# The first token tile and half of the first output weights, split while the attention ends

## The chip, the core and the metric

One core of a Trainium2 chip runs the kernel. The metric is the device time of one execution in microseconds; lower is better. Engines are named as the profile names them: PE is TensorE (its weight loads are PEld), DVE is VectorE, ACT is ScalarE, POOL is GpSimd, SP is the sync engine, whose queue issues most DMAs.

## What is computed

One layer of an encoder on 1024 tokens of 1024 features, all in float32:

```
h = rmsnorm(x, g1);  aq, ak, av, bq, bk, bv, cu = split(h @ w_in)
o_a = neighbourhood_attention(aq, ak, av)        # 4 heads,  256 columns
o_b = sliding_window_gqa(bq, bk, bv)             # 8 heads,  512 columns
o_c = multiscale_pool(cu, pool_w) * pool_scale   #           256 columns
x = x + concat(o_a, o_b, o_c) @ w_out            # the output projection
x = x + hierarchical_moe(rmsnorm(x, g2), ...)    # 32 experts, two for each token
out = rmsnorm(x, final_g)
```

## The kernel before

Each engine has its own program, written out by hand. The order of work on an engine is the order of its program, and engines wait for one another by semaphores alone.

Products that need float32 accuracy on TensorE are made of three products on split operands: an operand is cast to a high part (`fp32r`), and the low part is the operand less its high part. The output projection does so. The concatenated attention output lies transposed in `oT` (128 features x 8 feature tiles x 1024 tokens). For each of 8 token tiles `t`, `oThi[t]` and `oTlo[t]` are the two parts, 128x1024 each, made by `oT_high` (a cast on ACT, L1233) and `oT_low` (a subtraction on DVE, L1538). The weights come in two halves `n` of 512 columns, each in 8 slices `k` of 128x512: `load_wo` brings a raw slice to `woraw`, `wo_high` casts it to `wohi` (ACT, L1195) and `wo_low` subtracts to `wolo` (DVE, L1533). For the second half POOL makes both parts (L2026, L2028). `out_proj(n, t)` on PE (L877 to L879) runs over `k` and makes three products for each: high by high, low weight by high, high weight by low. It waits for `oTlo[t]`, and for `t = 0` at each `k` for `wolo[n][k]`. The residual tiles `xres` are added by `residual` on DVE (L1551).

Before it stands the attention: 8 steps of the neighbourhood attention, then 16 of the sliding window, two to a token tile. For a step, PE makes scores, DVE adds the bias and takes the maximum (L1507), ACT takes the exponential (L1178), DVE the reciprocal of the sum (L1514), POOL or DVE normalise (L2011, L1523), PE transposes the result in chunks of 128 columns (L812), DVE or ACT copies a chunk out of PSUM (`evacuate_chunk`, L492), PE multiplies by the values (L836), and ACT copies the finished token tile to `oT` (`o_evacuate`, L1190). The engines walk through a list of 104 ticks, `ticks`, and do in each what the plan puts there. The last step has number 23; its first chunk is evacuated by DVE in tick 99, its second by ACT in tick 100. The pooling's sums are made on POOL during the input projection and the first attention (16 operations, counted by `pool_step`); in tick 98 (`NU + POOL_LAG`) PE multiplies them by `pool_w` (`pooled`, L842) and ACT scales the four results into `oT` (L1214, counted by `pool_out`).

The end of the attention in the programs before:

- ACT, with the last chunk: it waits for all transposes, casts weight slices 0 and 1; then the last `o_evacuate`; then waits for `pool_out` and `o_out`, `oT_high(0)`, slices 2 to 7, `oT_high` of tiles 1 to 7.
- DVE, after the last evacuation: `wo_low` of slice 0, `oT_low(0)`, slices 1 to 7, `oT_low` of tiles 1 to 7, then the residuals.
- POOL: after its last normalisation it waits for all `oTlo`, then splits the second half's slices.
- SP: raw slices 0 to 3 after the first attention; then a wait for the last `o_evacuate` (`o_out`), slices 4 to 7 (two of them as two DMAs each), `xres` of tiles 0 and 1, and on to the second half.

Memory is shared by hand. Raw slices 4 to 7 lie at `V`, where the value rows `vtok` of the attention lie, which are read to its end; all of the second half's raw slices use the same four places. `TMP` holds the pooling's sums `pa` and `pb`, and later `x1T`, two tiles of transposed x1 for the router, first written by `x1T_take(0, 0)` on DVE (L1564). `wohi[0]` and `wolo[0]` lie over the attention's probabilities, so a slice may only be written when the step that used its place has been transposed.

Of the kernel before, what the change touches and what calls it, by code (L numbers as in the profile page):

```python
# [24 lines left out]
ALU = mybir.AluOpType  # L25
ACT = mybir.ActivationFunctionType
F32 = mybir.dt.float32
# [5 lines left out]
P = 128  # L33
# [3 lines left out]
KT = D // P  # L37
# [28 lines left out]
LAST_QUERIES = (5, 8)  # L66
SLOPES = tuple(2.0 ** -(h + 1) for h in range(SWA_HEADS))
POOL_LAG = 2
POOL_OPS = 16
PE_TILES = (1, 2, 4, 6)  # L70
SUM_TILES = (0, 3, 5, 7)
# [53 lines left out]
def encoder(nc, x, norm1_g, w_in, nat_win, swa_sink, pool_w, pool_scale, w_out, norm2_g,  # L125
            rg_w, rg_b, re_w, re_b, e_gate, e_up, e_down, final_g,
            c_sq, c_colmask, c_rowmask, c_alibi, c_iedge, c_misc, c_dest, out):
    steps, ticks = attention_plan()
# [5 lines left out]
    with ExitStack() as ctx:  # L134
# [5 lines left out]
        def at(name, shape, dt, off):  # L140
            return nc.alloc_sbuf_tensor_at(name, shape, dt, offset=base + int(off))
# [78 lines left out]
        wohi = [at(f"wohi{n}", [P, KT, 512], F32R, H + 32 * KB * (1 - n)) for n in range(2)]  # L220
        wolo = [at(f"wolo{n}", [P, KT, 512], F32R, H + 32 * KB * (1 - n) + 16 * KB) for n in range(2)]

        woraw = [at(f"woraw{i}", [P, 512], F32, TD + 15 * KB + 2048 * i if i < 4 else V + 2048 * (i - 4)) for i in range(8)]
        xres = [at(f"xres{i}", [P, 512], F32, V + 8192 + 2048 * i) for i in range(2)]
        x1 = at("x1", [P, TT, D], F32, TD)
        h2 = [at(f"h2{i}", [P, D], F32, CU + 4096 * i) for i in range(2)]
# [269 lines left out]
        def _(sp):  # L496
# [46 lines left out]
            def load_wo(n, k):  # L543
                c = n * KT + k
                if c >= 8:

                    sp.wait_ge(wolo_done[(c - 4) // KT], (c - 4) % KT + 1)
                cols = slice(n * 512, (n + 1) * 512)
                dst = woraw[wo_buf(c)]
                if 2 <= k < 6:  # L550

                    for g in range(2):
                        r0 = 256 + (4 * g + k - 2) * HD
                        sp.dma_start(dst[g * HD:(g + 1) * HD, :], w_out[0, r0:r0 + HD, cols]).then_inc(wo_in[wo_buf(c)], 16)
                else:
                    sp.dma_start(dst[:], w_out[0, k * P:(k + 1) * P, cols]).then_inc(wo_in[wo_buf(c)], 32)

            def load_xres(g):
                n, t = g // TT, g % TT
                if g >= 2:  # L560
                    sp.wait_ge(x1_done, g - 1)
                sp.dma_start(xres[g % 2][:], x[0, t * P:(t + 1) * P, n * 512:(n + 1) * 512]).then_inc(xr_in[g % 2], 16)

            sp.wait_ge(bias_done, 4 * NA_STEPS)
            for k in range(4):
                load_wo(0, k)
            sp.wait_ge(o_out, len(o_steps))
            for k in range(4, KT):
                load_wo(0, k)
            load_xres(0)  # L570
            load_xres(1)
            for k in range(4):
# [528 lines left out]
        def _(act):  # L1101
# [90 lines left out]
            def wo_high(n, k):  # L1192
                c = n * KT + k
                act.wait_ge(wo_in[wo_buf(c)], 32 * max(c // 4, 1))
                nc.scalar.copy(wohi[n][:, k, :], woraw[wo_buf(c)][:]).then_inc(wohi_done[n], 1)  # L1195

            pending = []
            for u, tick in enumerate(ticks):
                if u < NU:
                    exponentials(u)  # L1200
                if u in LAST_QUERIES:
                    projected(*PROJ[2 * MT - 2 + LAST_QUERIES.index(u)])
                g = u - 4 * NA_STEPS - 1
                if g in range(SWA_KV):

                    act.wait_ge(bias_done, 4 * NA_STEPS)
                    act.wait_ge(score_done, 4 * NA_STEPS)
                    nc.scalar.copy(khi[:, g, :], kb[:, g, :]).then_inc(khi_done, 1)
                if u == NU + POOL_LAG:
                    act.wait_ge(const_in, 16 * 10)  # L1210
                    for i in range(2):
                        for n in range(2):
                            act.wait_ge(pool_mm, 2 * i + n + 1)
                            nc.scalar.mul(oT[:, 6 + i, n * 512:(n + 1) * 512], ps[:, 2 * i + n, :],  # L1214
                                          pscale[:, i:i + 1]).then_inc(pool_out, 1)
                for s in pending:
                    o_evacuate(s)
                pending = []
                for kind, s, c in tick:
                    if kind == "T" and not by_vector(chunk_no[(s, c)]):  # L1220
                        evacuate_chunk(act, nc.scalar.copy, pt_a, s, c)
                    if kind == "T" and chunk_no[(s, c)] == len(chunk_no) - 1:

                        act.wait_ge(tr_done, len(chunk_no))
                        wo_high(0, 0)
                        wo_high(0, 1)
                    if kind == "V" and c == last_chunk[s]:
                        pending.append(s)
            for s in pending:
# [2 lines left out]
            def oT_high(t):  # L1232
                nc.scalar.copy(oThi[t][:], oT[:, :, t * P:(t + 1) * P]).then_inc(oThi_done, 1)  # L1233

            act.wait_ge(pool_out, 4)
            act.wait_ge(o_out, len(o_steps))
            oT_high(0)
            for k in range(2, KT):
                wo_high(0, k)
            for t in range(1, TT):  # L1240
                oT_high(t)

# [138 lines left out]
        def _(dve):  # L1381
# [130 lines left out]
            def reciprocal(u):  # L1512
                dve.wait_ge(exp_done, u + 1)
                nc.vector.reciprocal(esum[:, u:u + 1], esum[:, u:u + 1]).then_inc(recip_done, 1)  # L1514

            for u, tick in enumerate(ticks):
                if u < NU:
                    bias_and_max(u)
                if 0 <= u - 1 < NU:
                    reciprocal(u - 1)  # L1520
                    if norm_by_vector(u - 1):
                        dve.wait_ge(recip_done, u)
                        nc.vector.tensor_scalar(pbuf(u - 1), pbuf(u - 1), esum[:, u - 1:u], None, ALU.mult).then_inc(norm_v, 1)  # L1523
                if u in LAST_QUERIES:
                    queries_low(2 * MT - 2 + LAST_QUERIES.index(u))
                for kind, s, c in tick:
                    if kind == "T" and by_vector(chunk_no[(s, c)]):
                        evacuate_chunk(dve, nc.vector.tensor_copy, pt_v, s, c)
# [8 lines left out]
                dve.wait_ge(oThi_done, t + 1)  # L1537
                nc.vector.tensor_tensor(oTlo[t][:], oT[:, :, t * P:(t + 1) * P], oThi[t][:].bitcast(F32), ALU.subtract).then_inc(oTlo_done, 1)  # L1538

            for k in range(KT):  # L1540
                wo_low(0, k)
                if k == 0:
                    oT_low(0)
            for t in range(1, TT):
                oT_low(t)

# [136 lines left out]
            dve.wait_ge(g_in, 32)  # L1683
            for g in range(TT):
                residual(g)
            x1T_take(0, 0)
            for t in range(TT - 1):
                residual(TT + t)
                if t >= 1:
                    take_logits(t - 1)  # L1690
                if t == TG:
                    dve.wait_ge(wolo_done[1], KT)
                    choose_group(0)
                if t == TG + 1:
                    choose_second(0)
                    tile_hots(0)
                if t == TG + 2:
                    rows_of(0)
                normalise2(t)
                x1T_take(t + 1, 0)  # L1700
                if t == TG:
                    choose_first(0)
                if t == TG + 1:
                    step(v.tensor_reduce(rs[:, 18, :], rt2[:, 0:TG, :].rearrange("p t e -> p e t"), AX_X, ALU.add))
# [209 lines left out]
        def _(pool):  # L1914
# [104 lines left out]
                        gp.tensor_tensor(klo[:, g, :], kb[:, g, :], khi[:, g, :].bitcast(F32), ALU.subtract).then_inc(klo_done, 1)  # L2019


            pool.wait_ge(oTlo_done, TT)
            for k in range(KT):
                c = KT + k
# [129 lines left out]
```

## Time and profile before

| what | value |
|---|---|
| time, median of 3 runs | 783.02 us (781.76 to 783.30) |
| span of the profiled execution | 779.9 us |
| PE busy | 733.6 us (94%) |
| DVE, ACT, POOL busy | 67%, 54%, 42% of the span |
| attention, about | 173 to 321 us |
| output projection and router, about | 324 to 455 us |
| experts, about | 455 to 750 us |

The table says where the stages lie; the busy shares are averages over stages with different limits. What a change in one stage is worth is read from the waits of that stage. The profile gives no time of the profiled execution but its span; the median stands 3.1 us above it.

### The profile page before, as it was taken

The numbers are of one execution on the slowest core, as the hardware profiler recorded it, in microseconds if no ns is written. First come the engines' busy times: TensorE is split into PE (matmuls) and PEld (weight loads), VectorE is DVE, ScalarE is ACT, GpSimd is POOL, SyncE is SP. The second block draws the span as 40 slices with busy tenths as digits, with TensorE's granted clock in tenths as the row PEclk, the third lists the DMA queues.
The fourth block names the chain that finished last, engine by engine and source line by source line (L and its number), as shares of the span: only waits on it lengthen the run. The fifth ranks groups of instructions, "written<-read, shape, count | busy, mean of one in ns | idle before, by whom it ended". The sixth has DMA issues, their size and how long they took to land.

```text
span 779.9 us, 10739 instructions
## 1 busy us (share of the span) xinstructions
PE 733.6 (94%) x3977; PEld 544.3 (70%) x3977; DVE 520.8 (67%) x801; ACT 424.9 (54%) x630; POOL 330.4 (42%) x240
## 2 busy tenths in 40 slices
PE   6999999999996999899799989999999999999983
PEld 6888888876775676488688866666666666666641
DVE  5581111337876788441247789888888888888986
ACT  6410102226565788710022348887888887887925
POOL 3532354744646688061010025444544444543123
PEclk9999999999999899899899999999999999999998
DMA  8631101100001000331663589999999999999978
GB/s 277 146 90 55 55 27 55 55 0 1 2 3 54 1 1 1 116 106 49 216 207 144 167 319 348 378 389 382 375 386 385 388 392 383 371 387 380 395 296 350
DMA packets 64037, 158.53 MB, mean 203 GB/s; under 512 B 10360, under 2 KB 25312, under 8 KB 63984
## 3 DMA queue, kind: packets, MB, share of 16 engines
q1 hardware_dynamic: 57440, 140.38, 50.0%
q0 software_dynamic: 6400, 16.92, 6.5%
q8 instruction: 33, 0.54, 0.3%
q10 hardware_dynamic: 144, 0.52, 0.2%
q14 instruction: 20, 0.16, 0.1%
HBM read 143.12 MB, written 18.87 MB: 208 GB/s over the span
## 4 chain that ended last, share of the span: by engine, by line
PE 79%; DVE 7%; DMA 6%; ACT 3%; issue 2%; POOL 2%; SPq 1%; DVEq 0%; POOLq 0%; ACTq 0%
PE ps L994 7%; PE ps L999 7%; PE ps L1002 7%; PE ps L718 6%; PE ps L717 6%; PE ps L716 6%; PE ps L877 4%; PE ps L878 4%; PE ps L879 4%; PE ps L1025 3%; PE ps L1029 3%; PE ps L1021 3%; PE ps L812 3%; DMA wd<-in_expert_w_down 3%; PE ps L786 2%
## 5 line engine op out<-in xcount | busy, mean ns | idle before, releaser
L1779 DVE TENSOR_TENSOR wgulo<-wgu,unit 128x2048 fp32r<-128x2048 f32 x64 | 146.3, 2287 | 26.3 <-ACT unit L1278 26.3
L1278 ACT CAST unit<-wgu 128x2048 fp32r<-128x2048 f32 x64 | 122.8, 1918 | 2.5 <-DVE eid L1740 1.1
L2057 POOL DMA_INDIRECT expert_rows<-ysb,idx x32 | 71.7, 2240 | 106.5 <-ACT ysb L1325 105.5
L2050 POOL DMA_INDIRECT xg<-h_rows,idx x32 | 59.2, 1851 | 72.2 <-PE ps L970 59.6
L716 PE MATMUL ps<-hThi,whi 128*128 128x512 f32 x208 | 81.5, 392 | 0.0
L718 PE MATMUL ps<-hThi,wlo 128*128 128x512 f32 x208 | 81.0, 389 | 0.0
L717 PE MATMUL ps<-hTlo,whi 128*128 128x512 f32 x208 | 80.9, 389 | 0.0
L1785 DVE TENSOR_TENSOR wdlo<-wd,unit 128x2048 fp32r<-128x2048 f32 x32 | 73.1, 2285 | 2.5 <-ACT unit L1287 2.4
L994 PE MATMUL ps<-unit,xThi 128*80 128x512 f32 x256 | 70.9, 398 | 0.8 <-ACT xThi L1302 0.8
L999 PE MATMUL ps<-unit,xTlo 128*80 128x512 f32 x256 | 69.2, 391 | 0.0
L1002 PE MATMUL ps<-wgulo,xThi 128*80 128x512 f32 x256 | 69.1, 391 | 0.0
L2011 POOL TENSOR_SCALAR pswa<-pswa,esum 128x384 f32<-128x384 f32 (+1 forms) x48 | 55.3, 1167 | 19.1 <-DVE esum L1514 18.9
L1287 ACT CAST unit<-wd 128x2048 fp32r<-128x2048 f32 x32 | 61.1, 1910 | 3.9 <-DMA wd<-in_expert_w_down 3.9
L1390 DVE TENSOR_TENSOR wraw<-wraw,g1T 128x1024 f32<-128x1024 f32 x14 | 18.6, 1328 | 59.1 <-DMA wraw<-in_w_in 59.1
L877 PE MATMUL ps<-wohi,oThi 128*128 128x512 f32 x128 | 53.1, 415 | 3.1 <-DVE oTlo L1538 3.1
L999 PEld LDWEIGHTS ps<-unit,xTlo 128*80 128x80 f32 x256 | 37.8, 148 | 21.1 <-DVE xTlo L1792 0.2
L1002 PEld LDWEIGHTS ps<-wgulo,xThi 128*80 128x80 f32 x256 | 37.8, 148 | 21.1
L878 PE MATMUL ps<-wolo,oThi 128*128 128x512 f32 x128 | 51.3, 401 | 0.0
L879 PE MATMUL ps<-wohi,oTlo 128*128 128x512 f32 x128 | 51.2, 400 | 0.0
L994 PEld LDWEIGHTS ps<-unit,xThi 128*80 128x80 f32 x256 | 35.4, 149 | 16.7 <-ACT xThi L1302 0.9
L1178 ACT ACTIVATE pswa<-pswa,mneg 128x385 f32<-128x385 f32 (+1 forms) x64 | 37.7, 590 | 17.1 <-DVE mneg L1507 16.4
L1251 ACT ACTIVATE h<-x 128x1024 f32<-128x1024 f32 x7 | 7.4, 1057 | 71.0 <-DVE x L1551 71.0
(219 smaller groups left out, 1550.6 us busy)
## 6 DMA issues: line engine op xcount, KB each, us to landing
wgu<-in_expert_w_gate SPq DMA_DIRECT2D x64, 512.0 KB, 12.9
wgu<-in_expert_w_up SPq DMA_DIRECT2D x64, 512.0 KB, 14.4
wd<-in_expert_w_down SPq DMA_DIRECT2D x32, 1024.0 KB, 16.4
y<-expert_rows SPq DMA_DIRECT2D x16, 512.0 KB, 8.9
wraw<-in_w_in SPq DMA_DIRECT2D x14, 512.0 KB, 3.9
xin<-in_x SPq DMA_DIRECT2D x8, 512.0 KB, 5.4
xres<-in_x SPq DMA_DIRECT2D x16, 256.0 KB, 2.8
out<-fo SPq DMA_DIRECT2D x8, 512.0 KB, 3.2
```

The source lines that it names most:

```text
L716: nc.tensor.matmul(bank, whi[i % 2][:, k, :], hThi[:, k, cols], start=(k == 0), stop=False)
L717: nc.tensor.matmul(bank, whi[i % 2][:, k, :], hTlo[:, k, cols], start=False, stop=False)
L718: mm = nc.tensor.matmul(bank, wlo[i % 2][:, k, :], hThi[:, k, cols], start=False, stop=(k == KT - 1))
L877: nc.tensor.matmul(ps[:, g % 4, :], oThi[t][:, k, :], wohi[n][:, k, :], start=(k == 0), stop=False)
L878: nc.tensor.matmul(ps[:, g % 4, :], oThi[t][:, k, :], wolo[n][:, k, :], start=False, stop=False)
L879: mm = nc.tensor.matmul(ps[:, g % 4, :], oTlo[t][:, k, :], wohi[n][:, k, :], start=False, stop=(k == KT - 1))
L994: nc.tensor.matmul(bank, xThi[e % 2][:, 4 * a + k, :], hi[:, :, k * DE:(k + 1) * DE], start=(a == 0 and k == 0), stop=False)
L999: nc.tensor.matmul(bank, xTlo[e % 2][:, 4 * a + k, :], hi[:, :, k * DE:(k + 1) * DE], start=False, stop=False)
L1002: mm = nc.tensor.matmul(bank, xThi[e % 2][:, 4 * a + k, :], lo[:, :, k * DE:(k + 1) * DE], start=False, stop=(a == 1 and k == 3))
L1278: nc.scalar.copy(weight_unit(e, a)[:], raw_half(wgu, e, a)).then_inc(ahi_done, 1)
L1779: nc.vector.tensor_tensor(raw_half(wgulo, e, a), raw_half(wgu, e, a), weight_unit(e, a)[:].bitcast(F32), ALU.subtract).then_inc(alo_done, 1)
L1785: nc.vector.tensor_tensor(wdlo[e % RING][:].rearrange("p j d -> p (j d)").rearrange("p (a f) -> p a f", a=2), wd[e % RING][:].rearrange("p ...
```

## The change

POOL makes `oThi[0]`, as soon as the pooled columns and the first sliding-window tile are in `oT`. DVE splits weight slices 0 to 3 by itself (`wo_split`, both parts) in tick 98, in front of its last evacuation. ACT casts slices 4 and 5 where it cast 0 and 1, and 6 and 7 after the last `o_evacuate`, then waits for `oThi[0]` and goes on with tile 1. DVE takes `oT_low(0)` first and then the low parts of slices 4 to 7. Raw slices 4 to 7 lie at `TMP`; their loads wait for the end of the pooling's sums. Since `x1T` lies there too, the wait for the second half's split stands in front of `x1T_take(0, 0)`.

```diff
+WO_EARLY = 4
-        woraw = [at(f"woraw{i}", [P, 512], F32, TD + 15 * KB + 2048 * i if i < 4 else V + 2048 * (i - 4)) for i in range(8)]
+        woraw = [at(f"woraw{i}", [P, 512], F32, TD + 15 * KB + 2048 * i if i < 4 else TMP + 2048 * (i - 4)) for i in range(8)]
...
             for k in range(4):
                 load_wo(0, k)
-            sp.wait_ge(o_out, len(o_steps))
+            sp.wait_ge(pool_step, POOL_OPS)
             for k in range(4, KT):
                 load_wo(0, k)
+            sp.wait_ge(o_out, len(o_steps))
             load_xres(0)
...
                         act.wait_ge(tr_done, len(chunk_no))
-                        wo_high(0, 0)
-                        wo_high(0, 1)
+                        act.wait_ge(wohi_done[0], WO_EARLY)
+                        wo_high(0, WO_EARLY)
+                        wo_high(0, WO_EARLY + 1)
...
             act.wait_ge(o_out, len(o_steps))
-            oT_high(0)
-            for k in range(2, KT):
+            for k in range(WO_EARLY + 2, KT):
                 wo_high(0, k)
+            act.wait_ge(oThi_done, 1)
...
+            def wo_split(k):
+                before = len(steps) - 2
+                dve.wait_ge(tr_done, chunk_no[(before, last_chunk[before])] + 1)
+                dve.wait_ge(wo_in[k], 32)
+                nc.vector.tensor_copy(wohi[0][:, k, :], woraw[k][:]).then_inc(wohi_done[0], 1)
+                dve.wait_ge(wohi_done[0], k + 1)
+                nc.vector.tensor_tensor(wolo[0][:, k, :], woraw[k][:], wohi[0][:, k, :].bitcast(F32), ALU.subtract).then_inc(wolo_done[0], 1)
...
+                if u == NU + POOL_LAG:
+                    for k in range(WO_EARLY):
+                        wo_split(k)
                 for kind, s, c in tick:
                     if kind == "T" and by_vector(chunk_no[(s, c)]):
                         evacuate_chunk(dve, nc.vector.tensor_copy, pt_v, s, c)
...
-            for k in range(KT):
+            oT_low(0)
+            for k in range(WO_EARLY, KT):
                 wo_low(0, k)
-                if k == 0:
-                    oT_low(0)
...
+            dve.wait_ge(wolo_done[1], KT)
             x1T_take(0, 0)
...
                 if t == TG:
-                    dve.wait_ge(wolo_done[1], KT)
                     choose_group(0)
...
+            pool.wait_ge(pool_out, 4)
+            pool.wait_ge(o_out, NA_STEPS + 1)
+            gp.tensor_copy(oThi[0][:], oT[:, :, 0:P]).then_inc(oThi_done, 1)
+
             pool.wait_ge(oTlo_done, TT)
```

## Rows read from the trace of the kernel before

**Rows 1.** Chain of waits, end of the attention: start, length (us), engine, tile, line

```profile
318.88 1.96 PE ps L836 x8
...
320.87 0.59 ACT oT L1190
...
321.54 1.05 ACT oThi L1233
...
322.62 1.24 DVE oTlo L1538
```

**Rows 2.** PE in order of time: start, length, instruction, count [idle before, releaser]

```profile
239.43 0.66 PE L812 MATMUL ps<-ident,pna 128*128 128x128 f32 x4 [1.46 <-ACT ptna L487]
...
318.88 1.94 PE L836 MATMUL ps<-ptswa,vtok 128*64 128x512 f32 x8 [0.35 <-DVE ptswa L492]
323.90 0.80 PE L877 MATMUL ps<-wohi,oThi 128*128 128x512 f32 x1 [3.08 <-DVE oTlo L1538]
...
330.19 0.40 PE L877 MATMUL ps<-wohi,oThi 128*128 128x512 f32 x1
...
332.24 0.39 PE L877 MATMUL ps<-wohi,oThi 128*128 128x512 f32 x1
```

**Rows 3.** PE in windows: window, length, busy (instructions), granted clock, DMA share, GB/s

```profile
238.00:239.00 1.00, 0.00 (x0) 1.00 0.05 16
...
251.00:252.00 1.00, 0.00 (x0) 0.68 0.00 0
...
323.00:323.50 0.50, 0.00 (x0) 0.55 0.75 250
...
329.50:330.00 0.50, 0.50 (x3) 0.63 1.01 311
```

**Rows 4.** DVE and ACT in order of time around the last attention step

```profile
312.30 0.16 DVE L1514 RECIPROCAL esum<-esum 128x1 f32<-128x1 f32 x1
...
316.55 0.69 ACT L1214 ACTIVATE oT<-ps,pscale 128x512 f32<-128x512 f32 x1 [0.17 <-PE ps L842]
...
318.14 0.69 DVE L492 COPY ptswa<-ps 128x512 f32<-128x512 f32 x1 [5.68 <-PE ps L812]
```

**Rows 5.** DVE by line and shape: count | busy us, mean ns | idle before

```profile
L1523 DVE TENSOR_SCALAR pna<-pna,esum 128x512 f32<-128x512 f32 x8 | 4.0, 506 | 0.3
...
L1533 DVE TENSOR_TENSOR wolo<-woraw,wohi 128x512 fp32r<-128x512 f32 x8 | 5.3, 689 | 2.0 <-ACT wohi L1195 2.0
...
L1538 DVE TENSOR_TENSOR oTlo<-oT,oThi 128x1024 fp32r<-128x1024 f32 x8 | 9.3, 1220 | 2.5 <-ACT oThi L1233 2.5
```

**Rows 6.** POOL and DVE in order of time, where they meet, and POOL's cast

```profile
90.34 1.04 POOL L1926 CAST whi<-wraw 128x1024 fp32r<-128x1024 f32 x1 [7.37 <-PE ps L718]
...
210.32 2.36 POOL L1983 TENSOR_TENSOR cu<-pb,cu 128x1024 f32<-128x1024 f32 x1
210.96 2.04 DVE L1523 TENSOR_SCALAR pna<-pna,esum 128x576 f32<-128x576 f32 x1
...
214.52 1.92 POOL L2011 TENSOR_SCALAR pna<-pna,esum 128x576 f32<-128x576 f32 x1 [1.83 <-DVE esum L1514]
215.40 0.52 DVE L1523 TENSOR_SCALAR pna<-pna,esum 128x576 f32<-128x576 f32 x1
...
312.55 0.92 POOL L2011 TENSOR_SCALAR pswa<-pswa,esum 128x256 f32<-128x256 f32 x1 [0.33 <-DVE esum L1514]
```

**Rows 7.** Waits of the sync queue: who waited for whom, us, times, longest

```profile
SPq L554 <- ACT oT L1190: 85.4, 1, 85.4
```

**Rows 8.** POOL and DVE in order of time in the output projection

```profile
353.93 1.29 POOL L2028 TENSOR_TENSOR wolo<-woraw,wohi 128x512 fp32r<-128x512 f32 x1
...
373.68 0.69 DVE L1564 COPY x1T<-ps 128x512 f32<-128x512 f32 x1 [2.47 <-PE ps L890]
```

**Rows 9.** Chain of waits after the eighth product tile

```profile
370.52 0.33 SPq L592
...
373.37 9.98 DMA xres<-in_x
```

## The prediction

> **What bounds the kernel now.** I read three views of the stretch between the attention and the output projection: the chain of waits, TensorE's rows in order of time, and its granted clock in short windows. The chain [rows 1] shows that nothing runs beside anything there: TensorE's last attention products end at 320.84, then ScalarE copies the last attention tile out of PSUM, ScalarE makes the high part of token tile 0, VectorE makes its low part, and only then does the first product of the output projection start. TensorE stood idle for 3.08 us before it [rows 2]. The reader should see that three of these steps concern token tile 0 or its copy, and that tile 0 was complete long before: its attention columns come from the first step of each attention, its pooled columns from the pooling. Only the program order on ScalarE (tile 0 behind the last copy) makes it late.
>
> The second thing to see is the clock. TensorE stood idle from 320.84; in the window at 323.0 the mean granted clock is 0.55, so it fell there from full to half, and in the window at 329.5 it is 0.63, so it came back there [rows 3]. The output projection began at 1.2 GHz. From its first product to its sixteenth took 330.19 - 323.90 = 6.29 us [rows 2]. At the full clock the step is 0.228 us (the next nine, to 332.24, took 2.05 [rows 2]), so 15 steps would be 3.42: **2.87 us** are lost to the clock. The stage from there to about 370 is products end to end, so a start that is earlier moves all of it.
>
> **The change, part by part.** All times are of the profiled execution, whose span is 779.9; the median of the three runs is 783.02, so 3.1 us lie around the span, and I take them as unchanged.
>
> *Tile 0's high part on GpSimd.* It waits for the first sliding-window tile (done long before) and for the four pooled copies, the last of which ends at 316.55 + 0.69 = 317.24 [rows 4]. GpSimd's cast of 128x1024 took 1.04 in the input projection [rows 6]; the new one has the same size from a strided source. So the high part stands at 317.3 + 1.04 = 318.4 in place of 322.6. GpSimd is free: its last normalisation started at 312.55 and took 0.92 [rows 6].
>
> *Four slices split on VectorE.* In the program they stand before the evacuation of the last step's first chunk. VectorE finished its last reciprocal at 312.46 and then idled 5.68 us until 318.14 [rows 4]; that gap is the cover. Eight instructions go into it: four casts 128x512 and four subtractions 128x512. The subtraction is in the trace: 0.689 mean [rows 5]. A VectorE cast from SBUF to SBUF isn't. From below it is bounded by the one-input VectorE operation of that size in SBUF, 0.51; from above by the copy out of PSUM, 0.69 [rows 4, 5]. I take the lower value, since source and destination are alike. Cast and subtraction of a slice can't overlap, for the subtraction waits for its own cast; a slice is about 0.51 + 0.69 = 1.20, four are 4.8 (upper end 4 x 1.38 = 5.5), and the chain ends at 317.3 (upper end 318.0). Both are before 318.14, so the evacuation isn't late. Everything behind the splits on VectorE is that evacuation and then tile 0's low part; TensorE's last products wait for the evacuation. If the cover is gone, each us past 318.14 costs one us.
>
> *Tile 0's low part first.* VectorE takes it directly after the evacuation: 318.14 + 0.69 = 318.83, high part ready at 318.4, 1.22 us [rows 5]: ready at 320.1, before TensorE's 320.84. So the output projection starts at 320.84 instead of 323.90: **3.06 us**.
>
> *Its weights.* Products of slices 0 to 3 find both parts split. Slice 4 is wanted 12 products later, 320.84 + 12 x 0.228 = 323.6. ScalarE casts slices 4 and 5 where it cast 0 and 1 (behind the last transpose, before the last copy), VectorE subtracts them right behind the low part: 320.1 + 2 x 0.69 = 321.5. Slices 6 and 7 are cast after the last copy, which ends at 321.46 [rows 1], in at most 2 x 1.05 (the time of tile 0's cast, which has twice the columns [rows 1]), and are complete by 324.3 against 324.9 and 325.6. Tile 1 is wanted at 320.84 + 24 x 0.228 = 326.3; its high part is the next ScalarE work (323.6 to 324.7 by the same upper bound) and its low part ends at 326.0. It is the tightest of these, by 0.3 to 1.5 us; later tiles come every 1.2 us and are wanted every 5.4.
>
> *The clock.* TensorE's remaining pauses are those of before (0.35 us before its last products [rows 2]). An idle stretch of 1.46 us that ended at 239.43 left the clock at 1.00 in a window without a product [rows 2, 3]; the other fall near by, in the window at 251, also came while TensorE did nothing [rows 3]. With no pause at 320.84 the reason for the fall is gone: 2.87 us.
>
> *Raw slices 4 to 7 into the pooling's room.* The sync queue held these six DMAs behind a wait of 85.4 us for the last copy of the attention [rows 7]. Now it waits for the pooling, whose last operation ended at 210.32 + 2.36 = 212.7 [rows 6], in the first attention, for whose end the queue waits already; so the wait is free, and 1 MB more is read beside the attention, where the windows at 238 and 251 show the DMA engines idle [rows 3]. Price 0, and ScalarE's casts of slices 4 to 7 no longer wait for a landing.
>
> *The wait moved forward.* VectorE now waits for GpSimd's split of the second half before its first copy of transposed x1, for the room is shared. Behind it on VectorE stand residuals for which TensorE waits. GpSimd's last split ended at 353.93 + 1.29 = 355.2; the copy came at 373.68 [rows 8]. Both move forward with the low parts of the tiles, so a margin of 18 us stays. Price 0.
>
> *Downstream.* After the eighth product TensorE's progress releases the fetch of expert 0 at 370.52, and the 10 us for a residual tile queued behind it [rows 9] are counted from that release. The later fetches are released by TensorE's progress too. So the shift should reach the end.
>
> Sum: 3.06 + 2.87 = 5.93 us, 783.02 - 5.93 = **777.1**.
>
> **Where a rule speaks against it.** VectorE and GpSimd hinder each other in this trace: a VectorE scaling at 210.96 took 2.04, to just behind the end of a two-input GpSimd operation; but the same scaling at 215.40 took 0.52 in the middle of a GpSimd scaling of 1.92 [rows 6]. The Trainium skill, page "SBUF — State Buffer", section "Who interferes with whom", has whoever issues first hold the shared port for the whole instruction, and the other block fully. The first pair agrees, the second doesn't. By the rule, GpSimd's last normalisation, itself a scaling, puts its whole length into VectorE's chain: 312.46 + 0.92 + 4.8 = 318.2, and the sum would be 777.2; by the second pair it puts nothing there, and the sum stays.
>
> **The rivals.**
> 1. *The splits run past their cover.* The normalisation adds 0.92 and the casts take the upper value: 312.46 + 0.92 + 5.5 = 318.9; tile 0's cast on GpSimd may take a turn inside the chain, 1.04 more: 319.9. The evacuation is 0.8 to 1.8 late, TensorE pauses for 1.1 to 2.1 us, and 1.2 to 2.3 of the 3.06 remain, with the clock kept: 778 to 779, middle 778.5. For it: the collision at 210.96. Against: it needs several at once.
> 2. *The clock falls all the same*, or falls in a pause made by 1: 783.02 - 3.06 = 780.0. For it: the clock could answer to all of the attention's end, not to its last pause alone. Against: it was still full when the window at 323.0 began, and both falls shown came in windows with no product.
> 3. *The change doesn't bring what it says*: something else holds the first product, or a later stage paced by DMA gives the time back: 783.0. For it: the expert stage keeps the DMA engines busy. Against: its fetches are released by TensorE, not by a clock on the wall.
> 4. *Slower: the moved wait decides.* It costs once GpSimd's split of the second half ends after 367.7 (373.68 less the shift), one us for each us, and the kernel is slower than before once it ends after 373.7. Its last raw slices stand in the sync queue behind residual tiles 4 and 5. If those came so late that the chain ended 26 us after its 349 of the forecast, the time would be about 785. Nothing in the trace stretches it so.
>
> **How the numbers follow.** Forecast 777.1 with 0.66; rival 1, 778.5, 0.15; rival 2, 780.0, 0.08; rival 3, 783.0, 0.07; rival 4, 785, 0.04. The runs of before reach from 781.76 to 783.30, so the low end is 781.76 - 5.93 = 775.8, and the high end 780.0 takes in rival 1 and half of rival 2. A measurement of this kernel tells about 0.2% (1.6 us) from no change. The forecast and rivals 1 and 2 are faster by more than that: 0.89; rival 3 is the same: 0.07; rival 4 slower: 0.04.
>
> **What would show it.** In the profile after: eight VectorE operations between 312.4 and 318 and the evacuation still at about 318.1 (if later, rival 1); GpSimd's cast near 317.3 and tile 0's low part done before 320.8; the first output product directly behind the last attention product, with no idle time of TensorE before it; granted clock 1.00 in every window from 318 to 335 (if 0.50, rival 2); products 0.228 apart from the first; no wait at slices 4 to 7 or at tile 1; the release of expert 0's fetch at 364.6 in place of 370.5, and each later stage shorter by nothing. The prediction is wrong if the cast on VectorE is far longer than 0.69, or if the fetch comes 6 us earlier and the end doesn't.

## The result and the profile after

| | before | after |
|---|---|---|
| median, us | 783.24 (13 runs, 780.98 to 788.76) | 778.44 (13 runs, 775.03 to 783.4) |
| ratio, 95% interval | | 0.9935 (0.9917 to 0.9953) |
| span of the profiled execution | 779.9 | 773.2 |
| last chunk's transposes begin | 317.45 | 317.58 |
| first output product | 323.90 | 320.89 |
| fetch of expert 0 released | 370.52 | 364.73 |

The change makes the kernel 0.65% faster: 5.1 us (3.7 to 6.5) of 783.24. TensorE in order of time, after (start, length, instruction, count [idle before, releaser]); it answers [rows 2]:

```profile
317.58 1.09 PE L814 MATMUL ps<-ident,pswa 128*128 128x128 f32 x8
319.02 1.94 PE L838 MATMUL ps<-ptswa,vtok 128*64 128x512 f32 x8 [0.35 <-DVE ptswa L493]
320.89 0.50 PE L879 MATMUL ps<-wohi,oThi 128*128 128x512 f32 x1
321.23 0.40 PE L880 MATMUL ps<-wolo,oThi 128*128 128x512 f32 x1
...
324.42 0.39 PE L879 MATMUL ps<-wohi,oThi 128*128 128x512 f32 x1
...
326.46 0.39 PE L879 MATMUL ps<-wohi,oThi 128*128 128x512 f32 x1
```

The first product has no bracket: nothing was waited for. The sixteenth starts at 324.42, 3.53 after the first, and no later product of tile 0 or tile 1 has a bracket either. The granted clock stays whole; TensorE in windows, after (as [rows 3]):

```profile
318.00:324.00 6.00, 5.65 (x29) 3.50 (x28) 4.51 (x7) 4.83 (x9) 0.47 (x1) 1.00 0.21 72
324.00:330.00 6.00, 6.00 (x28) 4.99 (x27) 6.00 (x6) 5.47 (x6) 0.00 (x0) 1.00 0.74 190
```

VectorE in order of time, after, answering [rows 4]:

```profile
312.44 0.16 DVE L1517 RECIPROCAL esum<-esum 128x1 f32<-128x1 f32 x1
312.52 0.43 DVE L1524 CAST wohi<-woraw 128x512 fp32r<-128x512 f32 x1
312.98 0.85 DVE L1526 TENSOR_TENSOR wolo<-woraw,wohi 128x512 fp32r<-128x512 f32 x1
313.75 0.41 DVE L1524 CAST wohi<-woraw 128x512 fp32r<-128x512 f32 x1
314.19 0.69 DVE L1526 TENSOR_TENSOR wolo<-woraw,wohi 128x512 fp32r<-128x512 f32 x1
...
316.32 0.69 DVE L1526 TENSOR_TENSOR wolo<-woraw,wohi 128x512 fp32r<-128x512 f32 x1
318.27 0.69 DVE L493 COPY ptswa<-ps 128x512 f32<-128x512 f32 x1 [1.26 <-PE ps L814]
318.88 1.22 DVE L1553 TENSOR_TENSOR oTlo<-oT,oThi 128x1024 fp32r<-128x1024 f32 x1
```

The eight new instructions fill the gap of 5.68 but for 1.26, and the evacuation still waits for TensorE, not for them. GpSimd beside them, and the sync queue's release of expert 0's fetch (which answers [rows 9]):

```profile
312.69 1.04 POOL L2025 TENSOR_SCALAR pswa<-pswa,esum 128x256 f32<-128x256 f32 x1 [0.33 <-DVE esum L1517]
317.44 1.04 POOL L2038 CAST oThi<-oT 128x1024 fp32r<-128x1024 f32 x1 [3.71 <-ACT oT L1216]
```

```profile
364.73 0.33 SPq L594 DMA_DIRECT2D wgu<-in_expert_w_gate  x1
```

**How runs are compared below.** The start of a profile shifts (the last chunk's transposes began between 317.19 and 320.90 in the profiles of this case), so each stretch is measured from those transposes. The *release* below is the distance from their start to the issue of expert 0's fetch: 370.52 - 317.45 = 53.07 before, 364.73 - 317.58 = 47.15 after, 5.92 less.

### The profile page after: what moved, and what is told of

The parts are those of the page before. It is cut to its first block, busy times and chain, and to the rows that moved or that the text cites. A ratio compares the mean times of both kernels' runs of the same rounds, so it can differ in the third digit from the quotient of the medians.

```text
span 773.2 us, 10744 instructions
## 1 busy us (share of the span) xinstructions
PE 730.8 (95%) x3977; PEld 542.3 (70%) x3977; DVE 522.6 (68%) x805; ACT 422.0 (55%) x625; POOL 330.9 (43%) x241
## 4 chain that ended last, share of the span: by engine, by line
PE 83%; DVE 6%; DMA 4%; ACT 2%; issue 2%; POOL 1%; SPq 1%; DVEq 0%; POOLq 0%; ACTq 0%
PE ps L996 8%; PE ps L1001 8%; PE ps L1004 8%; PE ps L718 6%; PE ps L719 6%; PE ps L720 6%; PE ps L1027 4%; PE ps L1023 4%; PE ps L1031 4%; PE ps L879 4%; PE ps L881 3%; PE ps L880 3%; PE ps L814 3%; PE ps L972 2%; PE ps L788 2%
```

## Experiments

The first group takes single parts of the change, the second stretches the chain on VectorE, the third looks at the kernels again and at what is next. Gains in the table are of the release; ratios are against the kernel before, with 95% intervals.

| kernel | tile 0 early | early splits | early raw slices | release | less than before | ratio |
|---|---|---|---|---|---|---|
| before | | | | 53.07 | | |
| tile 0 only | yes | | | 52.31 | 0.76 | 1.0000 (0.9983 to 1.0018) |
| loads only | | | yes | 51.73 | 1.34 | 0.9998 (0.9982 to 1.0014) |
| no tile 0 | | yes | yes | 51.92 | 1.15 | 0.9998 (0.9978 to 1.0018) |
| late raw slices | yes | yes | | 52.42 | 0.65 | 1.0001 (0.9983 to 1.0020) |
| no early splits | yes | | yes | 48.03 | 5.04 | 0.9955 (0.9935 to 0.9974) |
| after | yes | yes | yes | 47.15 | 5.92 | 0.9935 (0.9917 to 0.9953) |

### Tile 0 alone

```diff
 # ScalarE
-            oT_high(0)
             for k in range(2, KT):
                 wo_high(0, k)
+            act.wait_ge(oThi_done, 1)
 # VectorE
+            oT_low(0)
             for k in range(KT):
                 wo_low(0, k)
-                if k == 0:
-                    oT_low(0)
 # GpSimd
+            pool.wait_ge(pool_out, 4)
+            pool.wait_ge(o_out, NA_STEPS + 1)
+            gp.tensor_copy(oThi[0][:], oT[:, :, 0:P]).then_inc(oThi_done, 1)
```

> The kernel before with tile 0 alone moved: GpSimd makes its high part, VectorE its low part directly after the last evacuation. Weight slices are split and raw slices loaded as before (0 and 1 behind the last transposes, 2 and 3 behind the last copy, 4 to 7 fetched only after it). Theory (both halves of the change are needed): the first product starts at about 320.9, but slice 2 comes at 322.9, slice 4 at about 326.3 and slice 7 at about 329.4, as before, so TensorE pauses several times and tile 1 starts near 330.5 to 331 against 332.2 before: 1 to 2 us faster than before. Rival (the early start alone brings it): the whole 5.9 us.

No gain: 783.89 us. TensorE in order of time, tile 0 alone (the rows with idle time before them):

```profile
323.92 0.50 PE L877 MATMUL ps<-wohi,oThi 128*128 128x512 f32 x1 [0.52 <-DVE wolo L1533]
327.22 0.50 PE L877 MATMUL ps<-wohi,oThi 128*128 128x512 f32 x1 [1.64 <-DVE wolo L1533]
328.69 0.66 PE L877 MATMUL ps<-wohi,oThi 128*128 128x512 f32 x1 [0.51 <-DVE wolo L1533]
```

The pause before the first product is gone, and its time comes back in pauses for the low parts of slices 2, 4 and 5; in the window at 329 the clock is at half. My expectation of 1 to 2 us was too high: the release gains 0.76.

### Everything but tile 0

```diff
             act.wait_ge(o_out, len(o_steps))
+            oT_high(0)
             for k in range(WO_EARLY + 2, KT):
                 wo_high(0, k)
-            act.wait_ge(oThi_done, 1)
 # GpSimd
-            pool.wait_ge(pool_out, 4)
-            pool.wait_ge(o_out, NA_STEPS + 1)
-            gp.tensor_copy(oThi[0][:], oT[:, :, 0:P]).then_inc(oThi_done, 1)
```

> The changed kernel with tile 0's high part back on ScalarE behind the last copy; the four early splits, the early raw slices and the moved wait stay. Theory (tile 0 alone holds the first product): first product at about 323.9 after an idle 3.1 us, clock half for some 5 to 6 us, the time of before within 1 us. Rival (the weights held it): the gain of the change, 5 to 6 us, mostly stays.

783.39 us, no gain, and the pause is the old one, to the hundredth. TensorE in order of time and in windows (here of TensorE alone: length, busy, granted clock, DMA share, GB/s):

```profile
325.00 0.50 PE L879 MATMUL ps<-wohi,oThi 128*128 128x512 f32 x1 [3.08 <-DVE oTlo L1553]
325.34 0.49 PE L880 MATMUL ps<-wolo,oThi 128*128 128x512 f32 x1
325.62 0.63 PE L881 MATMUL ps<-wohi,oTlo 128*128 128x512 f32 x1
```

```profile
325.00:326.00 1.00, 0.99 (x3) 0.75 0.14 53
328.00:329.00 1.00, 1.00 (x4) 0.54 0.71 215
```

The 5 to 6 us at half clock that I expected were too many. The clock fell only at about 325.5, when the products had already begun, and was full again at about 328.9, some 3.4 us later; that is the 1.15 at the release.

### Everything but the early raw slices

```diff
-            sp.wait_ge(pool_step, POOL_OPS)
+            sp.wait_ge(o_out, len(o_steps))
             for k in range(4, KT):
                 load_wo(0, k)
-            sp.wait_ge(o_out, len(o_steps))
 # ScalarE, the casts of slices 4 and 5 go behind the last copy
-                        wo_high(0, WO_EARLY)
-                        wo_high(0, WO_EARLY + 1)
...
-            for k in range(WO_EARLY + 2, KT):
+            for k in range(WO_EARLY, KT):
```

> The changed kernel with raw slices 4 to 7 loaded only after the last copy of the attention again, and so cast by ScalarE after it; tile 0, the four early splits, the place of the raw slices and the moved wait stay. Theory (the early loads are a part without which the rest is eaten): first product at about 320.9, but slice 4 lands near 324.9 and is split at about 326.3, where it is wanted at 323.6: a pause of some 2.7 us and smaller ones after it; tile 1 starts at 330 to 331 in place of 326.3; 1.5 to 2.5 us faster than before. Rival (four early slices give enough time): 5 to 6 us faster than before.

782.86 us: nothing is left of the gain, where I had expected 1.5 to 2.5 us. TensorE, then ScalarE, in order of time, and TensorE's window at the pause:

```profile
326.34 0.71 PE L878 MATMUL ps<-wohi,oThi 128*128 128x512 f32 x1 [2.58 <-DVE wolo L1545]
```

```profile
324.94 0.62 ACT L1196 CAST wohi<-woraw 128x512 fp32r<-128x512 f32 x1 [3.42 <-DMA woraw<-in_w_out]
```

```profile
327.00:328.00 1.00, 1.00 (x4) 0.73 (x3) 0.40 (x1) 0.06 (x1) 0.00 (x0) 0.50 0.82 260
```

The first product starts early (320.75), TensorE uses up four slices and then waits 2.58 us for the fifth, whose raw slice landed late; the clock falls at its end (0.50 in the window at 327). The pause has only moved to the next thing that was late.

### Everything but the early splits, and the loads alone

The first, against the changed kernel: ScalarE casts all eight slices (two before its last copy, six behind it) and VectorE subtracts them behind tile 0's low part.

```diff
-WO_EARLY = 4
+WO_EARLY = 0
...
-                        act.wait_ge(wohi_done[0], WO_EARLY)
```

The second also puts tile 0 back; against the kernel before:

```diff
-        woraw = [at(f"woraw{i}", [P, 512], F32, TD + 15 * KB + 2048 * i if i < 4 else V + 2048 * (i - 4)) for i in range(8)]
+        woraw = [at(f"woraw{i}", [P, 512], F32, TD + 15 * KB + 2048 * i if i < 4 else TMP + 2048 * (i - 4)) for i in range(8)]
...
-            sp.wait_ge(o_out, len(o_steps))
+            sp.wait_ge(pool_step, POOL_OPS)
             for k in range(4, KT):
                 load_wo(0, k)
+            sp.wait_ge(o_out, len(o_steps))
...
+            dve.wait_ge(wolo_done[1], KT)
             x1T_take(0, 0)
```

> The changed kernel with the four early splits on VectorE taken out: GpSimd makes tile 0's high part and the raw slices 4 to 7 come early, as in the changed kernel, but the slices 0 to 7 are cast on ScalarE and subtracted on VectorE as in the kernel before, behind tile 0's low part. Theory: the early raw slices and the early tile are what matters, and the conversion of a slice (0.57 on ScalarE, 0.65 on VectorE) nearly keeps up with the 0.68 us in which its three products are made. The low parts of slices 0 and 1 stand at about 320.7 and 321.3, the first product starts at about 320.9, TensorE pauses about 0.5 us at slice 2 and up to 0.7 at tile 1, and the clock stays at full. The release of expert 0's fetch then comes about 1.2 us later than in the changed kernel, near 365.9, and the time is 3.5 to 5 us below the kernel before. Rival: the early splits carry the gain. Without them the products run into their slices one after the other, the pauses put the clock down, the release comes at 369 to 370 and the time is that of the kernel before.

779.14 us. TensorE's only wait in the output projection's first tiles:

```profile
323.66 0.50 PE L879 MATMUL ps<-wohi,oThi 128*128 128x512 f32 x1 [0.52 <-DVE wolo L1547]
```

The theory holds: the first product comes 3.30 after the transposes (after: 3.31), the pause at slice 2 is 0.52, the clock stays at 1.00, and 5.04 of the 5.92 remain at the release. With the other two parts in place, the four splits on VectorE, the largest part of the diff, are worth 0.9 us at the release; the two times, whose intervals overlap, can't tell the kernels apart.

> The kernel before with only the raw slices 4 to 7 loaded early, into the pooling's room, and the wait for that room moved forward; tile 0 and all splits where they were. Theory: nothing by itself, since TensorE still waits some 3 us for tile 0, the clock falls there, and at half clock the slices are in time anyway: the first product near 323.9, the release near 370.4, ratio 1.000. Rival: the loads alone bring part of the gain (by the wait for raw slices that ScalarE no longer has): release 1 us or more earlier. Second rival: 1 MB more read beside the attention, or the wait moved forward, costs time: ratio above 1.002.

783.19 us. TensorE in order of time and in windows:

```profile
324.65 0.80 PE L879 MATMUL ps<-wohi,oThi 128*128 128x512 f32 x1 [3.08 <-DVE oTlo L1552]
```

```profile
324.00:325.00 1.00, 0.35 (x1) 0.35 (x2) 1.00 (x2) 1.00 (x3) 0.00 (x0) 0.64 0.89 340
325.00:326.00 1.00, 1.00 (x3) 0.81 (x3) 1.00 (x3) 1.00 (x3) 0.00 (x0) 0.50 0.08 29
...
328.00:329.00 1.00, 1.00 (x6) 0.82 (x5) 1.00 (x3) 1.00 (x2) 0.00 (x0) 1.00 0.85 223
```

The time is that of before. At the release the first rival has the size, but not the reason. It came 1.34 earlier, and all of it lies in the steps behind the first product: with the same 3.08 us of idle time the clock was at half for some 3.3 us, against some 6.8 before (323.05 to 329.87 by [rows 3]). Here it fell some 0.4 us before the first product, in the kernel before some 0.9. What sets the moment of the fall, and why the half clock was shorter, is open. The 1.34 does not show in the time, whose interval goes down to 1.4 us.

### The clock by itself

Small dummy products (24 in the trace) keep TensorE at work in the gap, in the kernel before and in the one without tile 0:

```diff
+            pe.wait_ge(pool_out, 4)
+            fill(12)
             for t in range(TT):
                 out_proj(0, t)
```

> The kernel before, with 12 small products (128x128, result not used) put on TensorE between the last attention product and the first output product; they are to fill the 3.06 us in which it stood idle, and nothing else is changed. Theory (half of the gain is clock that an idle TensorE loses): the first output product still starts at about 323.9, but the granted clock stays 1.00 and products come 0.228 apart from the first; 2.9 us faster than before, about 780.3. Rival (the clock falls because of the attention's end as a whole, or because the output projection starts in a burst): products still 0.43 apart for some 6 us and the time of before, 783.

> The changed kernel with tile 0's high part back on ScalarE behind the last copy (first product at about 323.9 on the clock of the changed one), and 12 small products (result not used) on TensorE in the idle stretch before it; splits, raw slices and the moved wait as changed. With slices 0 to 3 split and 4 to 7 loaded early, nothing should hold a product behind the first. Theory (the clock alone is worth 2.9 us once the slices are there): tile 1 starts 24 x 0.228 = 5.5 us after the first product, the fetch of expert 0 is released about 2.9 us earlier than with the idle stretch and 3.1 later than in the changed kernel; 2.9 us faster than before. Rival (the pauses that ate the clock's gain with the kernel before come from something other than late slices): 0 to 1.3 us faster than before.

In the kernel before: 782.63, ratio 0.9983 (0.9960 to 1.0005). In the other: 780.3, ratio 0.9964 (0.9946 to 0.9981). TensorE in order of time, first in the one, then in the other:

```profile
323.69 0.50 PE L877 MATMUL ps<-wohi,oThi 128*128 128x512 f32 x1 [0.20 <-DVE oTlo L1540]
328.38 0.50 PE L877 MATMUL ps<-wohi,oThi 128*128 128x512 f32 x1 [0.22 <-DVE wolo L1535]
330.14 0.50 PE L877 MATMUL ps<-wohi,oThi 128*128 128x512 f32 x1 [0.79 <-DVE wolo L1535]
331.62 0.50 PE L877 MATMUL ps<-wohi,oThi 128*128 128x512 f32 x1 [0.52 <-DVE oTlo L1540]
```

```profile
320.50 2.94 PE L931 MATMUL ps<-ones,ident 128*128 128x128 f32 x24
323.64 0.50 PE L879 MATMUL ps<-wohi,oThi 128*128 128x512 f32 x1 [0.20 <-DVE oTlo L1555]
```

In both the clock stays at 1.00 from 318 to 330. In the kernel before, the products at full speed overtake their operands (the waits are for slices 6 and 7 and for tile 1), and the release gains 0.26; the 2.9 us that I expected missed this. With the slices early no product behind the first waits, and the release is 50.32, 53.07 - 50.32 = 2.75 less than before: the 2.87 of the prediction, less 0.12. The filled gap alone makes 51.92 - 50.32 = 1.60 of it, not the 2.9 expected, for the same kernel with the idle gap had been at half clock for only some 3.4 us; the other 1.15 is that shorter stretch. So nearly half of the gain is the clock's, and it can be had only by a TensorE whose operands are there. Before, the half clock had hidden that the last slices and tile 1 came late.

### A longer chain on VectorE

One more subtraction to a scratch slice behind each of the first three splits, or two (`range(2 ...)`); what they write is overwritten later:

```diff
                 nc.vector.tensor_tensor(wolo[0][:, k, :], woraw[k][:], wohi[0][:, k, :].bitcast(F32), ALU.subtract).then_inc(wolo_done[0], 1)
+                for _ in range(1 if k < 3 else 0):
+                    nc.vector.tensor_tensor(wolo[0][:, 5, :], woraw[k][:], wohi[0][:, k, :].bitcast(F32), ALU.subtract).then_inc(extra, 1)
+                    extras[0] += 1
+                    dve.wait_ge(extra, extras[0])
```

> The changed kernel with three more subtractions 128x512 in VectorE's chain of splits (results not used), each 0.73 us with its wait: the chain would end at 316.94 + 2.2 = 319.1 and the last evacuation start 0.85 late. Theory (what runs past the cover costs its own length, and a short pause leaves the clock full): 0.9 us slower than the changed kernel if GpSimd's cast of tile 0 doesn't meet the chain; if that cast takes a turn inside it, as the two-input pair at 210.96 did, 1.0 more: 1.9 slower. Rival (a pause of 1.2 to 2.3 us lets the clock fall): 3 to 5 us slower than the changed kernel, products 0.43 apart at first.

> The changed kernel with six more subtractions in VectorE's chain of splits (results not used), 0.73 us each: the chain ends near 316.94 + 4.4 = 321.3, and 0.7 later if GpSimd's cast of tile 0 takes a turn inside it as it did with three; the last evacuation is 3.1 to 3.8 late and TensorE pauses for 3.4 to 4.1 us before its last attention products. Theory (a pause of that length costs the clock too): the granted clock falls before the products come back, and the kernel is 3.1 to 3.8 + about 3 us slower than the changed one, at or above the time of before. Rival (only the length counts): 3.1 to 3.8 slower than the changed kernel, clock 1.00 throughout.

With three: 780.51, ratio 0.9957 (0.9935 to 0.9979), release 48.74. With six: 784.41, ratio 1.0014 (0.9997 to 1.0031), release 52.46. TensorE, VectorE and GpSimd with three extra, then TensorE with six:

```profile
320.92 1.94 PE L839 MATMUL ps<-ptswa,vtok 128*64 128x512 f32 x8 [1.89 <-DVE ptswa L494]
```

```profile
318.39 1.14 DVE L1525 CAST wohi<-woraw 128x512 fp32r<-128x512 f32 x1
319.57 0.69 DVE L1527 TENSOR_TENSOR wolo<-woraw,wohi 128x512 fp32r<-128x512 f32 x1
```

```profile
317.79 1.47 POOL L2043 CAST oThi<-oT 128x1024 fp32r<-128x1024 f32 x1 [3.70 <-ACT oT L1217]
```

```profile
326.06 2.55 PE L839 MATMUL ps<-ptswa,vtok 128*64 128x512 f32 x8 [4.07 <-DVE ptswa L494]
```

Three subtractions (3 x 0.72 = 2.16 in the chain) use up the 1.26 of reserve, and GpSimd's cast of tile 0 takes a turn: VectorE's cast needs 1.14 in place of 0.43. TensorE's pause becomes 1.89 and the clock stays, so the release loses 1.59, the pause's growth of 1.54. With six, TensorE pauses for 4.07, the clock falls (0.50 in the window at 327.5) and the release loses 5.31: 3.72 more pause and 1.59 for the clock, where I had expected about 3. This is the prediction's first rival, made on purpose: while the clock is kept it costs what the pause grows.

VectorE's cast ended at 319.53, 0.27 after GpSimd's (319.26), and takes 0.42 by itself: it stood still nearly until GpSimd's was done. The Trainium skill (page "SBUF — State Buffer", section "Who interferes with whom") says of VectorE operations that use both ports, which a cast can, that the engine that issues first has the shared ports for its whole instruction and the other is fully blocked. The pair of casts agrees with that to within 0.15 us. GpSimd's cast took 0.43 longer too; it had begun beside a subtraction of VectorE, and no run takes the two apart.

### The two kernels profiled again

> The kernel before, unchanged, profiled a second time. In its first profile TensorE stood idle for 3.08 us ahead of the output projection, ran at half clock until 329.7 and took 6.29 us for 15 product steps, 2.87 more than at full clock. Two kernels with the same 3.08 us of idle time (the splits without tile 0, the loads alone) were at half clock for only about 3.3 us. Theory A: how long the clock stays at half differs between executions of one kernel; the 15 steps take another time here, between 3.4 and 6.3 us, and the predicted 2.87 is one draw of it. Theory B: it belongs to the kernel; the 15 steps take 6.3 us again. Beside it the second question: the clock fell in the router's products (about 10 us after the third expert fetch) in five of the twelve kernels, not in this one; if it falls here, that too belongs to the execution.

> The changed kernel, unchanged, profiled a second time. Both theories of the half clock: no idle time ahead of the output projection, 15 steps in 3.4 us at full clock, release of expert 0's fetch 45.7 us after TensorE's last attention products began, as in the first profile. If the clock falls in the router's products here, though not in the first profile, that fall belongs to the execution and costs 1.9 us between the third expert fetch and the first gather (17.0 in place of 15.2).

TensorE in the kernel before, profiled again (the first and the sixteenth product), and in the changed one:

```profile
323.85 0.79 PE L877 MATMUL ps<-wohi,oThi 128*128 128x512 f32 x1 [3.08 <-DVE oTlo L1538]
...
330.13 0.39 PE L877 MATMUL ps<-wohi,oThi 128*128 128x512 f32 x1
```

```profile
319.90 1.94 PE L838 MATMUL ps<-ptswa,vtok 128*64 128x512 f32 x8 [0.35 <-DVE ptswa L493]
321.77 0.50 PE L879 MATMUL ps<-wohi,oThi 128*128 128x512 f32 x1
```

15 steps took 6.28 again, so theory B holds for this kernel. The release lay 53.08 and 47.19 after the transposes, against 53.07 and 47.15. These distances come back to 0.05 us, while whole spans need not: 779.9 and 779.7 before, 773.2 and 775.3 after.

At the next long pause theory A holds instead. Behind the release TensorE waits for residual tile 8, before as after, and the clock falls there too, 10 to 14 us after the release: for some 6.8 us in the first profile of the kernel before and 3.4 in the second, and for 3.4 and 6.8 in those of the changed one. There the length belongs to the execution.

### The residual tiles first

The next wait of the changed kernel, in order of time on TensorE, is one of 4.39 us for residual tile 8. Its transfer is issued 2.64 us after the release, behind expert 0's weights, and takes 9.54 (before 9.98 [rows 9]):

```profile
367.37 9.54 DMA xres<-in_x
```

```profile
377.74 1.85 PE L892 MATMUL ps<-ident,x 128*128 128x128 f32 x8 [4.39 <-DVE x L1565]
```

Tiles 8 and 9 go ahead of the weights:

```diff
+            load_xres(8)
             sp.wait_ge(out_mm, TT)
+            load_xres(9)
             fetch_expert(0)
             for g in range(8, 2 * TT):
-                load_xres(g)
+                if g >= 10:
+                    load_xres(g)
```

> The changed kernel with one more change on the sync queue: the loads of residual tiles 8 and 9 are issued before the fetch of expert 0 instead of behind it. In the changed kernel the load of tile 8 is issued at 367.4 behind 3 MB and lands 9.5 us later, TensorE idles about 5 us for it and its clock falls. Expected: tile 8 is there when its product ends, no idle stretch near 373 to 378 and no fall there; 5.1 us of idle and some 1.7 us of clock less: 6 to 7 us faster than the changed kernel. Rival (a later wait takes its place, above all tile 10 behind expert 0 or expert 0 itself coming later): 0 to 4 us.

**771.43 us**, ratio to the kernel before 0.9869 (0.9840 to 0.9899): faster than both. TensorE in windows, after, then with the residual tiles first:

```profile
366.00:376.00 10.00, 7.35 (x35) 5.74 (x33) 0.69 (x1) 0.00 (x0) 0.00 (x0) 1.00 0.98 340
376.00:386.00 10.00, 8.26 (x41) 7.32 (x42) 4.46 (x5) 2.79 (x5) 1.50 (x4) 0.83 0.37 127
```

```profile
366.00:376.00 10.00, 10.00 (x52) 8.36 (x51) 3.27 (x4) 1.74 (x3) 0.81 (x2) 1.00 0.86 285
376.00:386.00 10.00, 10.00 (x61) 8.68 (x59) 5.19 (x7) 1.74 (x3) 0.80 (x2) 1.00 0.55 214
```

By the ratios (0.9869 against 0.9935, from different rounds) it is some 5.2 us faster than the changed kernel, a little less than the 6 to 7 expected. TensorE doesn't wait there any more and keeps its clock. The fetch itself comes 1.2 us later (release 48.32), and the third expert's fetch 6.2 us earlier (109.39 after the transposes against 115.61).

## Why the prediction was right

**The first product, 3.06.** Its distance from the last attention products is 320.89 - 319.02 = 1.87 against 323.90 - 318.88 = 5.02 [rows 2]: 3.15 less. The steps were as worked out: GpSimd's cast 317.44 to 318.48 (317.3 to 318.4 worked out), tile 0's low part ready at 320.10 (320.1).

**The cover on VectorE.** The chain ends at 316.32 + 0.69 = 317.01, not 317.3. The cast took 0.42, below the lower bound of 0.51: the nearest row, a one-input scaling, was too slow a stand-in. The other way went the meeting with GpSimd: beside its last normalisation the first subtraction took 0.85 for 0.69 and the normalisation 1.04 for 0.92 [rows 6]. That is 0.16 in the chain, between the 0 that I took and the 0.92 of the strict rule.

That rule was the one of the Trainium skill, page "SBUF — State Buffer", section "Who interferes with whom", which calls the ports that the two engines share an exclusive lock. For this pair the measurement differs from it: each engine lost less than 0.2 us, and neither waited for the other's end.

**The clock, 2.87.** 15 steps took 324.42 - 320.89 = 3.53 against 6.29: 2.76 less. The second profiles of both kernels give 2.71, and early slices with a busy gap 2.75 at the release. Rival 2 said that the clock might fall with the end of the attention as such. At this place it fell only with a pause of 2.58 us or more, or with a series of pauses (tile 0 alone: 0.52, 1.64, 0.51); it was kept after one of 1.89 and with the gap filled. Against the rival I had also said that the falls come in windows without a product; without tile 0 it fell when products were running again. The 2.87 is what the half clock cost in the kernel before, twice: with the same pause two other kernels lost 1.34 and 1.15 less.

**The early raw slices, "price 0".** This is the term that I sized wrongly. I looked for what the loads cost, which is nothing (the sync queue's wait of [rows 7] is 81.8 and stands behind them now), and said of their use only that ScalarE no longer waits for a landing. Without them the pause of 3.08 turns into one of 2.58 at slice 4, the clock falls at its end, and the 5.92 of the whole change shrinks to 0.65. I had computed when slices 4 to 7 would be wanted, but not when they would have come without the loads: ScalarE's cast of slice 4 came at 324.94 there, after 3.42 us of waiting for the DMA. The sum was right, because the change does include the loads; a reader who took it apart by my prices would have kept the splits (0.9 us) and could have dropped the loads.

**Slices and tile 1 in time.** No product of the output projection's first two tiles has a bracket. Tile 1's low part was ready at about 325.0 (323.80 + 1.22), 1.4 before it was wanted: the upper end of the margin that I gave.

**The moved wait, price 0.** GpSimd's last split of the second half ended at 348.57 + 1.29 = 349.86 and the first copy of transposed x1 came at 367.97; the margin is 18.1, as forecast.

**Downstream.** The release came 5.92 earlier in the first profiles and 5.89 in the second, against a sum of 5.93. From the release to the end of the span it took 409.4 and 409.2 before, 408.5 and 409.7 after. No loss shows there beyond its spread, so rival 3 is out. This rest ran from 408.5 to 411.8 among all kernels here, leaving out the one with the residual tiles first, and no order in it could be found. So the times can't tell 5.93 from the measured 5.1 (3.7 to 6.5): the forecast of 777.1 lay 1.3 below the median of 778.44, and it is the release that bears out the sum. The transfer of [rows 9] does not count from the release, as I wrote, but from its own issue, 2.85 us later (2.64 after); the shift is the same.

## What to carry over

Where a stage waits for one late operand, list when each operand behind it would come if nothing else were changed: the next late one takes over the pause. Here the early tile brings 0.76 at the release alone and the early loads 1.34, neither of which shows in the time; together they bring 5.04, and 5.92 with the early splits (which were not tried alone). A stage at half clock hides operands that come late, so a gain from the clock has to be priced with the operands at full speed. Compare stages by a distance between two events inside the trace, not by spans, which differed by 2 us between two profiles of one kernel. The distance to the release came back to 0.05 us; one with a fall of the clock inside need not (next section).

## What was not expected

The granted clock also fell while TensorE was busy with the many small products of the router's stage (dummy ones among them, line 931), in some executions and not in others of the same kernel. TensorE in windows, the changed kernel profiled again:

```profile
436.00:440.00 4.00, 3.94 (x28) 3.86 (x27) 1.97 (x4) 1.84 (x3) 0.77 (x2) 0.74 0.89 238
440.00:444.00 4.00, 4.00 (x26) 4.00 (x26) 3.48 (x20) 1.83 (x1) 0.00 (x0) 0.50 0.96 341
```

The same 26 products there took 4.47 us against 3.12 in its first profile, and the stretch from the third expert's fetch to the first gather 17.04 against 15.18. The kernel before did it too: 15.19 in its first profile, 17.04 in its second. It was in seven of the fourteen profiles (in three others the clock fell some 20 us later), and in one of two for each of these kernels, so it belongs to the execution. It is a noise of up to 1.9 us in a single profile, a third of what this change brings. It began 3 to 4 us after that fetch, not 10 as I wrote. What sets it off stays open: no run tried it.
